# The memory projection's eight matmul groups placed between the gates, the key transposes and the chunks of the state scan

### What is the reference?

```python
def gmlp_spatial_gate(u, v, w_s, b_s, ln_g, ln_b):
    v = layer_norm(gelu(v), ln_g, ln_b)
    s = einsum('gts,bcsgd->bctgd', tril(w_s), vc) + b_s        # 4 groups: the gates
    return gelu(u) * s, v

def hgrn2_scan(q, f_logit, i, lb, S0):                         # chunks of 64 frames
    def step(S, blk):
        o = einsum('bhtk,bhkv->bhtv', qb * exp(G), S) + einsum('bhts,bhsv->bhtv', att, vb)
        S = exp(G_end) * S + einsum('bhsk,bhsv->bhkv', kb * exp(G_end - G), vb)
        return S, o

def even_mixer(h, S0, ...):
    u, v, q, f, i, g = split(h @ w_in)
    a_out, v_rows = gmlp_spatial_gate(u, v, ...)
    o, S = hgrn2_scan(q, f, i, lb, S0)
    mixed = concatenate([a_out, rms_norm(o, out_g) * silu(g)])
    return mixed @ w_out, v_rows, S

def memory_kv(mem, g_mem, w_k, w_v, k_g):                      # 256 memory tokens, once for each layer
    m = rms_norm(mem, g_mem)
    return rms_norm((m @ w_k).reshape(B, M, 4, 128), k_g), (m @ w_v).reshape(B, M, 4, 128)

# layer 0: even_mixer, cross_attn on memory_kv, dense SwiGLU; layer 1: windowed attention, cross_attn, top-2-of-8 experts
```

### What does the change do?

The eight groups of eight matmuls are taken out of their two blocks. Layer 0's four groups stand before, between and behind the transposes of the gate's values (`vn`) and the four gates; layer 1's transposes follow, then the scan's keys (`kp`) and the key transposes of layer 0; layer 1's four groups follow chunks 0 to 3 of the scan one by one, and its key transposes stand behind chunk 4. ScalarE's and VectorE's shares of the work are put in the matching order. The gates' products go to `uT` and the scan's to `gateT` in place instead of to `hT`, and the output projection reads them there, as `mixedT`. The core of the diff:

```diff
+    mixedT = [x[:, h * T:(h + 1) * T] for x in (uT, gateT) for h in range(4)]
...
     plan("wsT", "misc")
-    for l in range(2):
+
+    def plan_memory_tokens(l):
         for c in range(2):
             plan(("ckT", l, c), "misc")
         for g in range(4):
             plan(("mT", l, g), "misc")
-        for w in "kv":
-            for c in range(2):
-                plan(("mem" + w, l, c), "proj")
-        for c in range(2):
-            plan(("mkT", l, c), "misc")
+
+    plan_memory_tokens(0)
+    plan(("memk", 0, 0), "proj")
     for b in range(3):
         plan(("vn", b), "misc")
-    for g in range(4):
-        plan(("gate", g), "misc")
+    plan(("memk", 0, 1), "proj")
+    plan(("gate", 0), "misc")
+    plan(("gate", 1), "misc")
+    plan(("memv", 0, 0), "proj")
+    plan(("gate", 2), "misc")
+    plan(("gate", 3), "misc")
+    plan(("memv", 0, 1), "proj")
+    plan_memory_tokens(1)
     for g in range(5):
         plan(("kp", g), "misc")
+    for c in range(2):
+        plan(("mkT", 0, c), "misc")
+    MEMORY_AFTER = [("memk", 1, 0), ("memk", 1, 1), ("memv", 1, 0), ("memv", 1, 1)]
     for c in range(NCH):
         plan(("S", c), 6 + c % 2)
         plan(("o", c), 4 + c % 2)
+        if c < 4:
+            plan(MEMORY_AFTER[c], "proj")
     turn["misc"] = 0
+    for c in range(2):
+        plan(("mkT", 1, c), "misc")
...
-                ins = mm(out[:, 0:T], w[:, k * width + m * P:k * width + (m + 1) * P], x[:, k, :],
+                ins = mm(out[:, 0:T], w[:, k * width + m * P:k * width + (m + 1) * P], x[k],
...
         pe.wait_ge(sg("memn_scaled"), 2)
-        for l in range(2):
+
+        def memory_transposes(l):
             raw = split(mem_kT_p[:, l].rearrange("p h m -> p (h m)"), 2)
             for c in range(2):
                 transposes(("ckT", l, c), [(h * P, raw[:, c, h * P:(h + 1) * P]) for h in range(4)])
             for g in range(4):
                 c, k = divmod(g, 2)
                 transposes(("mT", l, g), [(i * P, memn[:, c, (4 * k + i) * P:(4 * k + i + 1) * P]) for i in range(4)])
-            read(pe, ("mT", l, 3))
-            for name in "kv":
-                w = split(weights(pe, f"{name}{l}"), KC)
-                for c in range(2):
-                    out = start(("mem" + name, l, c))
-                    for k in range(KC):
-                        ins = mm(out, hT[:, k, c * P:(c + 1) * P], w[:, k], start=k == 0, stop=k == KC - 1)
-                    end(ins, ("mem" + name, l, c))
+
+        def memory(name, l, c):
+            if c == 0 and name == "memk":
+                read(pe, ("mT", l, 3))
+            w = split(weights(pe, f"{name[3]}{l}"), KC)
+            out = start((name, l, c))
+            for k in range(KC):
+                ins = mm(out, hT[:, k, c * P:(c + 1) * P], w[:, k], start=k == 0, stop=k == KC - 1)
+            end(ins, (name, l, c))
+
+        def memory_keys(l):
             for c in range(2):
                 pe.wait_ge(sg("mk_ready"), 2 * l + c + 1)
                 transposes(("mkT", l, c), [(h * P, mkn[l][:, c, h * P:(h + 1) * P]) for h in range(4)])
 
-        for b, (t0, n) in enumerate(BLOCKS):
-            pe.wait_ge(sg("vn_ready"), 4)
-            transposes(("vn", b), [(g * P, vT[:, g * T + t0:g * T + t0 + n]) for g in range(4)])
-        read(pe, ("vn", 2))
-        read(pe, "wsT")
-        for g in range(4):
+        def gate(g):
             out = start(("gate", g))
             for b, (t0, n) in enumerate(BLOCKS):
                 mm(out[:, t0:t0 + n], vnat[0:n, b, g * P:(g + 1) * P], wsT[0:n, g, 0:n], start=True, stop=False)
                 ins = mm(out[:, t0:t0 + n], ones[0:1, :], bsr[0:1, g * P:g * P + n], start=False, stop=True)
             end(ins, ("gate", g))
 
+        memory_transposes(0)
+        memory("memk", 0, 0)
+        for b, (t0, n) in enumerate(BLOCKS):
+            pe.wait_ge(sg("vn_ready"), 4)
+            transposes(("vn", b), [(g * P, vT[:, g * T + t0:g * T + t0 + n]) for g in range(4)])
+        memory("memk", 0, 1)
+        read(pe, ("vn", 2))
+        read(pe, "wsT")
+        gate(0)
+        gate(1)
+        memory("memv", 0, 0)
+        gate(2)
+        gate(3)
+        memory("memv", 0, 1)
+        memory_transposes(1)
         pe.wait_ge(sg("kp_ready"), 1)
         for g in range(5):
             transposes(("kp", g), [(i * P, kT[:, (4 * g + i) * CH:(4 * g + i + 1) * CH]) for i in range(4)])
+        memory_keys(0)
...
+            if c < 4:
+                memory(*MEMORY_AFTER[c])
+        memory_keys(1)
         for h in range(4):
             pe.wait_ge(sg("o_sq"), h + 1)
             out = start(("on", h))
             end(mm(out[:, 0:T], ones_h, vT[:, h * T:(h + 1) * T], start=True, stop=True), ("on", h))
         for m in range(KC):
             w = weights(pe, f"wo{m // 4}")
-            project(("wo", m), w, 512, m % 4, hT, KC, ready=mixed_chunk)
+            project(("wo", m), w, 512, m % 4, mixedT, KC, ready=mixed_chunk)
...
+        cached_keys(0)
+        memory_rstd(0, 0)
+        memory_rstd(0, 1)
+        memory_values(0, 0)
+        memory_values(0, 1)
+        cached_keys(1)
         for g in range(5):
             out = full(act, ("kp", g))
             A(kp[0:CH, 4 * g:4 * g + 4], split(out[0:CH, :], 4), ACT.Copy).then_inc(freed(("kp", g)), 1)
-        for c in range(NCH):
-            out = full(act, ("o", c))
-            A(split(oT, 4)[:, :, c * CH:(c + 1) * CH], split(out[:, 0:256], 4), ACT.Copy).then_inc(freed(("o", c)), 1)
+        memory_keys(0)
+        attended(0)
+        memory_rstd(1, 0)
+        attended(1)
+        memory_rstd(1, 1)
+        attended(2)
+        memory_values(1, 0)
+        attended(3)
+        memory_values(1, 1)
+        attended(4)
+        for c in (3, 4):
             act.wait_ge(freed(("o", c)), use[("o", c)][1] + 1)
+        memory_keys(1)
...
+        def gated_units(g):
+            key = ("gate", g)
+            out = full(dve, key)
+            V.tensor_tensor(head(uT, g), head(uT, g), out[:, 0:T], ALU.mult).then_inc(freed(key), 1)
...
+        memory_key_norm(0, 0)
         for b, (t0, n) in enumerate(BLOCKS):
             key = ("vn", b)
             out = full(dve, key)
             V.tensor_copy(vnat[0:n, b], out[0:n]).then_inc(freed(key), 1)
+        memory_key_norm(0, 1)
         for g in range(4):
-            key = ("gate", g)
-            out = full(dve, key)
-            V.tensor_tensor(hT[:, g], head(uT, g), out[:, 0:T], ALU.mult).then_inc(freed(key), 1)
-
+            gated_units(g)
+        memory_tokens(1)
...
+            if c < 2:
+                memory_key_norm(1, c)
         for h in range(4):
             dve.wait_ge(sg("o_rstd"), h + 1)
             link(V.scalar_tensor_tensor(head(vT, h), head(oT, h), prm[:, R_OUT:R_OUT + 1], head(vT, h), ALU.mult, ALU.mult))
-            V.tensor_tensor(hT[:, 4 + h], head(vT, h), head(gateT, h), ALU.mult).then_inc(sg("mixed"), 1)
+            V.tensor_tensor(head(gateT, h), head(vT, h), head(gateT, h), ALU.mult).then_inc(sg("mixed"), 1)
```

More of the change, by code:

```diff
@@ L1339, in _, with cached_keys @@
         A(gend, G.rearrange("p (c t) -> p c t", t=CH)[:, :, CH - 1], ACT.Exp).then_inc(sg("chunk_exp"), 1)
-        for l in range(2):
+        def cached_keys(l):
             for c in range(2):
@@ L1344, in _, with memory_rstd, memory_values, memory_keys @@
                 A(mem_kT_s[:, l, :, c * P:(c + 1) * P], split(out, 4), ACT.Copy).then_inc(freed(("ckT", l, c)), 1)
[L1345 to L1352, removed]
+        def memory_rstd(l, c):
+            act.wait_ge(sg("mk_squares"), 2 * l + c + 1)
+            s = stat[:, 16 + 8 * (2 * l + c):24 + 8 * (2 * l + c)]
+            link(A(s[:, 4:8], s[:, 0:4], ACT.Ln, bias=eps, scale=1.0 / P))
+            A(s[:, 0:4], s[:, 4:8], ACT.Exp, scale=-0.5).then_inc(sg("mk_rstd"), 1)
+        def memory_values(l, c):
+            out = full(act, ("memv", l, c))
+            A(mem_v_p[:, l, c], out, ACT.Copy).then_inc(freed(("memv", l, c)), 1)
+        def memory_keys(l):
             for c in range(2):
@@ L1355, in _, with attended @@
                 A(mem_kT_p[:, l, :, c * P:(c + 1) * P], split(out, 4), ACT.Copy).then_inc(freed(("mkT", l, c)), 1)
+        def attended(c):
+            out = full(act, ("o", c))
+            A(split(oT, 4)[:, :, c * CH:(c + 1) * CH], split(out[:, 0:256], 4), ACT.Copy).then_inc(freed(("o", c)), 1)
+        cached_keys(0)
[4 more added lines that the diff above has]
+        cached_keys(1)
         for g in range(5):
@@ L1813, in _, with memory_key_norm @@
         dve.wait_ge(sg("vn_ready"), 4)
[L1814 to L1818, removed]
-                out = full(dve, key)
[L1820 to L1830, removed]
+        def memory_key_norm(l, c):
+            key = ("memk", l, c)
+            out = full(dve, key)
+            y = mkn[l][:, c]
+            junk = iT[:, 0:512]
+            s = stat[:, 16 + 8 * (2 * l + c):24 + 8 * (2 * l + c)]
+            V.tensor_copy(y, out).then_inc(freed(key), 1)
```

(12 more changed lines are left out.)

### Where does the old version spend its time?

How to read it: one execution, slowest core, us unless ns; L and a number is a source line. 1 busy time by engine, 2 the same in 40 slices (tenths; PEclk the granted TensorE clock), 3 DMA queues, 4 the chain that set the end, 5 groups by cost and what they waited for, 6 DMA issues and landing times.

```text
span 1688.1 us, 21822 instructions
## 1 busy us (share of the span) xinstructions
PE 1561.7 (93%) x7915; PEld 1294.2 (77%) x7915; DVE 1074.9 (64%) x1030; ACT 868.9 (51%) x957; POOL 82.0 (5%) x96
## 2 busy tenths in 40 slices
PE   4998999989999999889896999999999999999993
PEld 3996467778999984568685888888888888888882
DVE  3666312355444334564544888888888888888883
ACT  3454112244333221443434777777777777777771
POOL 2011000210000001100001000000000000000001
PEclk8999977999999999779977999999999999999996
DMA  8332430487553450401048999999999999999963
GB/s 257 138 112 82 143 110 14 148 235 207 148 149 113 154 183 5 154 1 50 1 170 316 389 393 393 391 393 384 371 383 367 391 357 390 371 386 381 371 229 107
DMA packets 218285, 394.06 MB, mean 233 GB/s; under 512 B 10835, under 2 KB 84134, under 8 KB 218230
## 3 DMA queue, kind: packets, MB, share of 16 engines
q1 hardware_dynamic: 208950, 359.48, 59.8%
q0 software_dynamic: 9280, 33.86, 6.4%
HBM read 368.92 MB, written 24.38 MB: 233 GB/s over the span
## 4 chain that ended last, share of the span: by engine, by line
PE 51%; ACT 2%; DVE 2%; issue 2%; DMA 1%; POOL 1%; POOLq 0%; DVEq 0%; ACTq 0%
PE bank L1160 26%; PE bank L1178 13%; PE bank L812 3%; PE bank L1164 3%; PE bank L1091 1%; PE bank L1188 1%; ACT part L1546 1%; PE bank L789 1%; PE bank L1065 1%; DMA view<-slots,view 1%; POOL slots L731 1%; PE bank L830 1%; ACT view L1523 0%; DVE view L1666 0%; PE bank L988 0%
## 5 line engine op out<-in xcount | busy, mean ns | idle before, releaser
L2136 DVE TENSOR_TENSOR part<-view,part 128x2048 fp32r<-128x2048 f32 x264 | 604.1, 2291 | 96.5 <-ACT part L1546 95.7
L1546 ACT ACTIVATE part<-view 128x2048 fp32r<-128x2048 f32 x264 | 506.5, 1919 | 138.7 <-PE bank L1160 86.0
L1160 PE MATMUL bank<-part,xg 128*128 128x512 f32 x1920 | 452.2, 393 | 0.7 <-DVE xg L2141 0.7
L1160 PEld LDWEIGHTS bank<-part,xg 128*128 128x128 f32 x1920 | 359.9, 189 | 75.2 <-issue 1.1
L1178 PE MATMUL bank<-part,hidT 128*128 128x512 f32 x1056 | 248.0, 390 | 6.8 <-DVE hidT L2154 6.8
L1178 PEld LDWEIGHTS bank<-part,hidT 128*128 128x128 f32 x1056 | 197.6, 188 | 49.2 <-DVE part L2136 8.1
L1019 PE MATMUL bank<-hT,ffn_w 128*128 128x320 f32 x1056 | 157.4, 311 | 3.2 <-DVE hT L1661 3.1
L1019 PEld LDWEIGHTS bank<-hT,ffn_w 128*128 128x128 f32 x1056 | 156.1, 189 | 4.8 <-issue 3.3
L812 PE MATMUL bank<-h,e_tile 128*128 128x320 f32 x576 | 91.3, 321 | 12.4 <-DVE h L1661 6.3
L812 PEld LDWEIGHTS bank<-h,e_tile 128*128 128x128 f32 x576 | 88.8, 197 | 14.6 <-DVE e_tile L1652 7.1
L789 PE MATMUL bank<-view,view 128*128 128x128 f32 (+4 forms) x369 | 58.4, 321 | 29.0 <-DMA view<-in_xattn_q_norm 13.8
(11 more groups left out here) (260 smaller groups left out, 1549.2 us busy)
## 6 DMA issues: line engine op xcount, KB each, us to landing
view<-in_moe_w SPq DMA_DIRECT2D x528, 512.0 KB, 6.7
view<-in_ffn_w SPq DMA_DIRECT2D x44, 512.0 KB, 5.1
slots<-view POOLq DMA_DIRECT2D x5, 2560.0 KB, 13.9
view<-in_even_w_in SPq DMA_DIRECT2D x6, 2048.0 KB, 15.4
view<-in_ffn_w SPq DMA_DIRECT2D x8, 1408.0 KB, 6.2
view<-in_attn_w_in SPq DMA_DIRECT2D x3, 2048.0 KB, 7.9
view<-slots POOLq DMA_DIRECT2D x9, 512.0 KB, 6.7
view<-in_xattn_w_k SPq DMA_DIRECT2D x2, 2048.0 KB, 10.0
```

The lines of the kernel that those rows point to most:

```text
L1160: ins = mm(H[g][w], xg[x][:, at], part[u % 3][r][:, (2 * c + w) * 512:(2 * c + w + 1) * 512], start=begin and n == 0, stop=done and n == 2)
L1546: A(part[u % 3][0], RAW[u % DEEP], ACT.Copy).then_inc(sg("split_hi"), 1)
L2136: V.tensor_tensor(part[u % 3][1], RAW[u % DEEP], part[u % 3][0].bitcast(F32), ALU.subtract).then_inc(sg("split_lo"), 1)
```

### How fast was the old version?

| | us |
|---|---|
| median of 3 runs | 1688.25 (1685.16 to 1689.69) |
| profiled execution, device time | 1689.67 |
| its span, first to last instruction | 1688.1 |
| TensorE matmul busy | 1561.7 (93%) |
| VectorE busy | 1074.9 (64%) |
| ScalarE busy | 868.9 (51%) |
| TensorE clock granted, mean | 0.942 |

### What did the forecast say?

The prediction took TensorE to bound the stretch, with small matmuls at the lower clock: 1688.25 - 19 (full clock) + 6 (remaining falls) - 2 (idle) + 2 (wait at the head norms) = about 1675 us, range 1667 to 1684 us.

### Did it help?

The kernel now needs 0.57% less time.

The changed kernel takes 1679.80 us (median of 4, 1678.22 to 1681.28) against 1688.97 us of the kernel before: a ratio of 0.9943, with a 95% interval of 0.9924 to 0.9962, or 9 us less. Its profiled span is 1679.7 us, the one before 1688.1 us, 8.4 us less. From the first matmul of the memory projection to the first of the output projection, 115.67 us became 108.45 us: 7.2 of those 8.4 us lie in the stretch that was reordered.

What follows compares the result with a forecast made beforehand.

Steps and rivals of the forecast that it cites:

- What bounds the stretch: Memory projection to output projection: TensorE bounds it, hardly idle, with about 44 us of small matmuls at the lower clock.
- 19 us to be won at full clock: Small matmuls of gates, keys, chunks and head norms: their 44 us would be about 25 at full clock.
- falls that would remain: Some of the gates and the last stretch from chunk 4: clock still falls there, about 6 us taken back.
- way to a slower kernel: Every small stretch falls; seven dense groups behind pay 2.6 us each, 18 us in all: near 1704 us; slower: chance 0.06.
- Waits and the end: Idle of 1.27 and 0.68 us goes behind dense work; layer 1's key turning adds 1 to 2 us before head norms.

### Why was the prediction right, and which term was off?

**What bounds the stretch: right.** The prediction said that between the memory projection and the output projection TensorE, never idle for long, ran some 44 us of small matmuls at the lower of its two clock levels (1.2 of 2.4 GHz), and that this is where time can be won. By the granted clock of its parts the kernel before spent 44.6 us of the stretch at half clock, the changed one 27.2 us, and the stretch became 7.2 us shorter.

**The main cause: the clock.** Of the 7.2 us, 5.2 us are the same matmuls in less time: TensorE was busy for 111.6 us of the stretch at a mean granted clock of 0.81 before, and for 106.4 us at 0.87 after. Dense matmul groups between the chunks of the scan keep the clock up while the chunks run: the five chunks took 28.4 us before and 18.2 us after. With four unread dense groups put between the chunks of the old order, and no work moved or taken away, the chunks also fell to 18.0 us, though the kernel as a whole took about 21 us more for the added work. The waits that the change hides are the smaller part: TensorE's idle time in the stretch went from 4.1 to 2.0 us.

**The size: one term too small.** The prediction set 19 us to be won at full clock and took back 6 us for falls that would remain. It named the places about right: the clock fell in both pairs of gates, at the end of two of the five chunks or right behind it, and behind the last chunk. But its sum did not say who pays; only its way to a slower kernel charged the dense groups. The clock goes during the small matmuls or right behind them, and the dense group that follows then runs in part at half clock: four of eight groups took 8.4 to 10.2 us instead of 7.0 to 7.1, and the eight together 8.9 us more than before. The 27.2 us left at half clock would be some 15.6 us at full clock, an estimate by the 1.16 and 2.02 us that a chunk's state takes at the two levels. So the falls that remained cost about 12 us, not 6, which accounts for the 5 us between the predicted 1675 us and the measured 1679.8. With six of the eight groups cut into halves, so that no run of gates or chunk work is as long, the clock stayed at 1.00 from the first group to the last chunk and the kernel took 1671.8 us, 8 us less again, with the same 2.0 us of idle time.

**Waits and the end: about right, in part for another reason.** It expected idle of about 2 us to go, 1.27 us ahead of the second layer's groups and 0.68 us ahead of the scan, and 1 to 2 us to come in front of the head norms. Ahead of the last chunk 2.6 us went: the 1.27 us, a wait of 1.10 us ahead of the gates that it had not named, and a part of the 0.68 us, of which 0.42 us stayed. The end grew by 2.5 us, 1.9 us of it the key transposes at half clock and 0.6 us a new wait for ScalarE.

**The feared side.** The prediction's way to a slower kernel, 1704 us, was that every run of small matmuls falls to half clock and each dense group behind one runs half its length at half clock. Half of the groups did pay, on average 2.2 us each (8.9 / 4), but the small matmuls in front of them had by then run mostly at full clock.

The Trainium skill's page "TensorE: Matmul & The Clock Gate" (section "HAM oscillation — how this bites in real kernels") describes a kernel in which each tile starts at the low clock because the engine waited for data before it, again and again. The dense groups here agree with the pattern: 10.17 us for one that started low, 7.13 us for one that did not. They differ in what came before: TensorE was busy for 2.00 of 2.00 us when the clock fell behind the gates, so a row of busy time is not enough to tell that the clock will hold.

**What stays open.** The gates and the scan's part were also tried alone, and the two do not add up: with layer 0's groups between the gates and layer 1's in one block the kernel took 1679.5 us, as fast as the whole change, with the clock falling in one pair of gates and not in both. With layer 1's groups between the chunks and layer 0's in one block it took 1681.0 to 1683.7 us in six runs and 1692.7 to 1695.7 us in four; the four had the lower mean granted clock (0.940 to 0.942, the six 0.947 to 0.948), and where they lost it no trace shows. So the share of either half in the 9 us is not settled.

### What carries over to other kernels?

Before moving work to fill gaps, read the granted clock beside the busy time: a TensorE that is 100% busy can still run at half speed, and dense work already in the program can be spread through the small matmuls at no cost in instructions. Spread it finely: one dense group of 7 us behind each 4 to 5 us of small work won 9 us, and with most of the groups in halves it was 17 us. When pricing such a change, charge the fall also to the work that follows it: here the dense groups behind the falls took up to 10.2 us instead of 7.1.

### What was not expected?

- Transposes gave the clock back: in the kernel before, at half clock through the gates, the granted clock was 1.00 again in the window of 242 to 244 us, behind 4.40 us of key transposes. With only layer 1's groups spread out, it rose from 0.50 to 1.00 in the middle of 7.54 us of transposes without an idle gap. Chunks and gates, just as busy, lost it. What in them makes the difference was not tried.
- Two runs of the same order of instructions differ in where the clock falls: the stretch from the first memory group to layer 0's last took 44.86 us in one kernel and 41.66 us in another with the same 124 matmul instructions in it. The unchanged kernel varies in the same way: of its 13 runs the fastest, 1684.8 us, had the highest mean granted clock (0.948), and the slowest, 1701.5 us, the lowest (0.934).
